# Two tables of the state-space branch swap places in SBUF and in the load queue

### Which function is being tuned?

```python
def encoder_layer(x, h0_re, h0_im, hist, pos0, p):
    h = x + 0.5 * rms_norm(swiglu(rms_norm(x, p["ffn1_pre_g"]), p["ffn1_w_in"], p["ffn1_w_out"]), p["ffn1_post_g"])
    z = rms_norm(h, p["mix_pre_g"])
    proj = z @ p["w_in"] + p["b_in"]
    u_ssm = proj[..., :D_SSM]
    ...
    merged = g_ssm * y_ssm + g_pool * y_pool
    h = h + rms_norm(merged @ p["w_out"], p["mix_post_g"])
    h = h + 0.5 * rms_norm(swiglu(rms_norm(h, p["ffn2_pre_g"]), p["ffn2_w_in"], p["ffn2_w_out"]), p["ffn2_post_g"])

def s5_branch(u, ...):
    v_re = jnp.einsum("btgc,gpc->tbgp", ug, bb_re)
    v_im = jnp.einsum("btgc,gpc->tbgp", ug, bb_im)
    ...
    _, _, s_re, s_im = lax.associative_scan(_complex_scan_combine, (a_re, a_im, v_re, v_im), axis=0)
    y = (jnp.einsum("tbgp,gcp->btgc", s_re, c_re.astype(f32))
         - jnp.einsum("tbgp,gcp->btgc", s_im, c_im.astype(f32)))
```

### Which lines change?

Tables 0 and 2 exchange their places in SBUF and in SyncE's program, and their waits go with the places. Table 0 is now issued between weight units 5 and 6, ahead of u's first return, table 2 behind the second return; table 1 stays behind the first return, table 3 behind weight unit 11.

```diff
--- before.py
+++ after.py
@@ -227,7 +227,7 @@
 
         u_half = [view(x_reg, 512 * i, BW) for i in range(4)]
         ur = [view(x_reg, 2048, 8, K), view(x_reg, 3072, 8, K), view(raw_reg, 0, 8, K), view(raw_reg, 1024, 8, K)]
-        table = [view(big, 12288, T_END), view(ring, 4096, T_END), view(big, 20480, T_END), view(x_reg, 4096, T_END)]
+        table = [view(big, 20480, T_END), view(ring, 4096, T_END), view(big, 12288, T_END), view(x_reg, 4096, T_END)]
         dec, yv = view(tb_, 0, PJ, K), view(tb_, 512, 2, 8 * OWN)
         hw, hfin = view(tb_, 784, 2, PJ, OWN + 1), view(tb_, 928, 2, NPAIR)
         hw_by_half = view(rpost, N, 2 * PJ, 2, OWN)
@@ -1194,12 +1194,12 @@
         def sp_table(sp, j):
 
             if j == 0:
-                sp.wait_ge(pe_block, U_END)
+                sp.wait_ge(t_done, 16)
+                sp.wait_ge(toep_stored, 4 * 128)
             if j == 1:
                 sp.wait_ge(pe_block, U_END)
             if j == 2:
-                sp.wait_ge(t_done, 16)
-                sp.wait_ge(toep_stored, 4 * 128)
+                sp.wait_ge(pe_block, U_END)
             if j == 3:
                 sp.wait_ge(h_own_done, 2)
                 sp.wait_ge(z_own_done, 2 * DT)
@@ -1605,13 +1605,13 @@
                         sp.wait_ge(tables_stored, 48 * 4)
                     sp.dma_start(xres[b][:, m, :], a["x"][b, :, m, :]).then_inc(x_back[b], 16)
             sp_own(sp, 0, 6)
-            sp_table(sp, 2)
+            sp_table(sp, 0)
             sp_own(sp, 6, 8)
             sp_ur(sp, 0)
-            sp_table(sp, 0)
             sp_table(sp, 1)
             sp_own(sp, 8, 9)
             sp_ur(sp, 1)
+            sp_table(sp, 2)
             sp_own(sp, 9, 12)
             sp_table(sp, 3)
             sp_own(sp, 12, 19)
```

### What did one profiled run look like?

The page is one execution under the profiler, slowest core; times in us unless marked ns, Lnnn a source line. Parts: engine busy times, 40 slices in busy tenths (PEclk is TensorE's granted clock), DMA queues, the critical chain, the costliest instruction groups (busy, mean ns, idle before and its releaser), DMA issues.

```text
span 1023.4 us, 14304 instructions; the slowest of 8 cores (1015.0 to 1023.4 us)
## 1 busy us (share of the span) xinstructions
PE 987.8 (97%) x5372; PEld 856.5 (84%) x5372; DVE 605.9 (59%) x1127; ACT 352.2 (34%) x657; POOL 100.6 (10%) x213
## 2 busy tenths in 40 slices
PE   7999999989999999999999999999997989899997
PEld 7888888878888888887888888888886889899997
DVE  1796667885968778664455469965653944222202
ACT  3552342323233333334444456554351012210000
POOL 0000005800000000000001022300426000000000
PEclk7999999999999999999999999999997879899999
DMA  8221323223443534267867876763199839778870
GB/s 262 85 63 43 116 67 111 70 62 95 148 114 108 146 93 117 83 183 189 239 204 223 222 201 200 204 207 113 32 305 255 295 120 311 232 260 283 284 261 22
DMA packets 81189, 169.66 MB, mean 166 GB/s; under 512 B 13280, under 2 KB 27104, under 8 KB 80608
## 3 DMA queue, kind: packets, MB, share of 16 engines
q1 hardware_dynamic: 79392, 166.37, 54.0%
q10 hardware_dynamic: 1728, 2.38, 0.6%
HBM read 147.38 MB, written 23.43 MB: 167 GB/s over the span
## 4 chain that ended last, share of the span: by engine, by line
PE 83%; DVE 7%; POOL 5%; DMA 2%; issue 2%; ACT 1%; SPq 1%; DVEq 0%; POOLq 0%; ACTq 0%
PE bank L399 21%; PE bank L400 20%; PE bank L401 20%; PE bank L1510 8%; PE bank L1536 4%; PE bank L1121 2%; PE bank L1451 1%; PE bank L1420 1%; DMA big_own_sb<-tables_dram 1%; DMA u_dram<-x_reg_sb 1%; PE bank L429 1%; DVE big_parts_sb L733 1%; DVE x_reg_sb L754 1%; PE bank L1945 1%; POOL big_own_sb L492 1%
## 5 line engine op out<-in xcount | busy, mean ns | idle before, releaser
L342 DVE TENSOR_TENSOR ring_parts_sb<-raw_reg_sb,ring_parts_sb 128x512 fp32r<-128x512 f32 x310 | 214.1, 720 | 162.6 <-ACT ring_parts_sb L337 161.9
L399 PE MATMUL bank<-big_parts_sb,ring_parts_sb 128*128 128x512 f32 x692 | 272.0, 393 | 6.2 <-DVE tc_sb L675 3.1
L400 PE MATMUL bank<-big_parts_sb,ring_parts_sb 128*128 128x512 f32 x692 | 270.7, 391 | 0.0
L401 PE MATMUL bank<-big_parts_sb,ring_parts_sb 128*128 128x512 f32 x692 | 270.6, 391 | 0.0
L337 ACT ACTIVATE ring_parts_sb<-raw_reg_sb 128x512 fp32r<-128x512 f32 x310 | 179.2, 623 | 103.0 <-PE bank L401 101.9
L399 PEld LDWEIGHTS bank<-big_parts_sb,ring_parts_sb 128*128 128x128 f32 x692 | 130.8, 189 | 35.6 <-DVE tc_sb L675 4.0
L401 PEld LDWEIGHTS bank<-big_parts_sb,ring_parts_sb 128*128 128x128 f32 x692 | 130.7, 189 | 27.4
L400 PEld LDWEIGHTS bank<-big_parts_sb,ring_parts_sb 128*128 128x128 f32 x692 | 130.7, 189 | 26.7
L399 PE MATMUL bank<-ring_parts_sb 128*128 128x512 f32 x352 | 137.3, 390 | 0.0
L401 PE MATMUL bank<-ring_parts_sb 128*128 128x512 f32 x352 | 137.0, 389 | 0.0
L400 PE MATMUL bank<-ring_parts_sb 128*128 128x512 f32 x352 | 136.9, 389 | 0.0
(11 more groups left out here) (248 smaller groups left out, 880.0 us busy)
## 6 DMA issues: line engine op xcount, KB each, us to landing
big_own_sb<-w_own SPq DMA_DIRECT2D x103, 512.0 KB, 5.3
raw_reg_sb<-w_gv SPq DMA_DIRECT2D x44, 512.0 KB, 4.6
raw_reg_sb<-w_out SPq DMA_DIRECT2D x88, 256.0 KB, 4.0
raw_reg_sb<-hid_dram SPq DMA_DIRECT2D x88, 256.0 KB, 3.3
tables_dram<-x_reg_sb SPq DMA_DIRECT2D x12, 512.0 KB, 6.9
hid_dram<-ta_sb SPq DMA_DIRECT2D x22, 256.0 KB, 5.3
hid_dram<-tb_sb SPq DMA_DIRECT2D x22, 256.0 KB, 5.0
x_reg_sb<-x SPq DMA_DIRECT2D x8, 512.0 KB, 13.0
```

The lines of the kernel that those rows point to most:

```text
L342: tt(w_lo[i], src, w_hi[i].bitcast(F32), ALU.subtract).then_inc(w_ready, 1)
L399: nc.tensor.matmul(out, ll, rh_, start=first, stop=False, skip_group_check=again)
L400: nc.tensor.matmul(out, lh, rh_, start=False, stop=False, skip_group_check=again)
L401: return nc.tensor.matmul(out, lh, rl, start=False, stop=last, skip_group_check=again)
```

### How long did it take before?

| | us |
|---|---|
| median of 3 runs (1024.4 to 1027.76) | 1024.5 |
| the profiled execution | 1025.16 |
| its span, slowest core | 1023.4 |
| spans of the 8 cores | 1015.0 to 1023.4 |
| PE (TensorE) busy | 987.8 (97%) |
| DVE (VectorE) busy | 605.9 (59%) |
| share of the chain that ended last: PE | 83% |
| share of the chain: DVE, DMA | 7%, 2% |

### Did it help?

The edit hardly moved the run time (-0.31%).

The changed kernel takes 1021.26 us (median of 6 runs, 1021.0 to 1021.83), the kernel before 1025.87 us beside it (6 runs, 1023.1 to 1027.76). The ratio is 0.9969, with a 95% interval of 0.9956 to 0.9982: about 3.2 us of 1024.5, between 1.8 and 4.5 us. The medians of the six and six runs alone lie 4.6 us apart, but those of the kernel before spread over 4.7 us, and 16 more executions of it beside the first experiments have a median of 1024.4 us. Executions in which the cores of one die ran at a lower granted clock are left out of all ratios, and of the times given for the experiments. TensorE, VectorE, ScalarE and GpSimd run the same instructions in the same order as before; only SyncE's order of issues differs.

A forecast was written before the change was run, and what follows sets the result against it. TensorE is busy nearly everywhere, but in the state-space branch waits for VectorE, whose chain of four tables waits first for table 0. 6.5 us less about 0.8 gives 5.7: 1018.8 us, range 1016.2 to 1022.5.

The forecast's parts named there:

- the 6.5 us at the head of the sum: Before table 0's product: 4.82 us of TensorE idling gone plus 1.7 from full clock, so VectorE's first multiplication comes earlier.
- the 0.8 that it took off: Charge for late products in the state-space branch: table 2 delayed 0 to 1.5 us, table 3 up to 1 us.
- Table 1 in time: Table 1, now in table 0's place in the queue, should land near 782, against before 788.63, early enough.
- Table 2's risk: Table 2, behind the second return, lands at 795 to 798; TensorE must start by 796 to 798: 0 to 1.5 us delay.
- The way to the slower side: Second return's issues still end at 789, table 2 needs 18 us, its product ends near 810.5; kernel 1028.5 us; slower 0.05.
- What follows passes it on: Behind the state-space branch's tables TensorE works without gaps, so the 5.7 us gain reaches the kernel's time.

### Why was the prediction right in its direction and too large in its size?

**The main cause.** Before, TensorE had to wait for table 0 of the four coefficient tables, and VectorE, which makes one pass per table, waited with it; the change lets the table land early. With the old arrangement kept and only that wait removed (table 0 not loaded) the kernel took 0.9966 of before (0.9956 to 0.9977); the change itself gives 0.9969 (0.9956 to 0.9982). With table 0's issue alone put back behind u's first return, the changed kernel went back to 0.9988 (0.9975 to 1.0001), part of it because VectorE then also waited for table 2's product, 0.62 to 1.72 us on five of the eight cores.

**The step that failed: the 6.5 us at the head of the sum.** The prediction took the idle time of 4.82 us and 1.7 us of slow product from one core and let the kernel gain them, less 0.8. Its 1018.8 us was a gain of 5.7; the measured one is about 3.2 (1.8 to 4.5), at 1021.26 us. The mechanism was right and the term was mis-sized, for two reasons that the runs show: on the mean core it measured 2.62 us of wait and 0.90 of slow product, 3.5 in place of 6.5, and 0.7 of these were lost again.

First, the profiled core was the slowest of its execution and the one that had waited longest. The same wait was 0.91 to 4.82 us on the eight cores, 2.62 on average. The slow product came only with the longer waits: after 0.91 to 1.76 us of idling it took 1.97 us, after 2.34 us 2.73, after 4.82 us 3.68 at a granted clock of 0.50 (1.2 GHz). The stretch from the moment table 0's product was due to the end of VectorE's fourth pass and the copy behind it took 45.0 to 49.9 us before and 44.3 to 44.5 after. So that core gained 5.6 us there and the mean core 2.8. The kernel's time is that of its slowest core, and once the waits are level another core is slowest: core 5 went from 1023.4 to 1015.7 us, but core 0, 1017.7 before, ended the kernel at 1019.2, and in the six executions after the change the slowest was core 0, 4, 7, 2, 6 and 0. Nor is it always core 5 that waits longest: in the execution of the kernel before with GpSimd's pooling windows left out it was core 1, with 4.28 us. Over 16 executions before and 6 after, the slowest core gained 3.1 us and the mean core 1.8.

Second, 0.9 us of the 6.5 on the profiled core, and 0.7 on the mean core, was given back at once. VectorE's first pass, moved earlier, now runs beside GpSimd's arithmetic of the pooling branch's windows: it takes 10.6 to 10.7 us, against 9.7 to 9.8 on the four cores that used to wait longest. With the windows left out of the changed kernel it took 9.7 us again, and the stretch 43.4 us on seven cores. The Trainium skill, "GPSIMD Engine Reference", section "Specifications", has GpSimd's SBUF interfaces shared with VectorE, with contention for VectorE instructions that run in a 2-port mode or have two SBUF inputs. The trace agrees for the second kind: the multiplications of an SBUF operand with a PSUM bank kept their 0.68 us, while the sum of two SBUF operands went from 0.69 to 0.83 and two of the short products from 0.23 to 0.39 and 0.49. The copies of one SBUF operand grew as well, from 0.48 to 0.65 for the two; in which mode they ran no run shows.

For the profiled core the forecast of 5.7 us came close to its measured 5.6 by luck: the 0.8 that it took off stood for late tables, which cost nothing, and the 0.9 that was lost in fact, to GpSimd, was not in the sum.

**Table 1 in time: right.** It was expected near 782 and early enough. On all eight cores its product started when VectorE had freed the banks, 4.64 to 4.65 us after table 0's product started, and not upon the table.

**Table 2's risk: right timing, wrong charge.** The second return was expected to be issued by 783, and table 2 to be in use at 796 to 798. The returns' issues ended between 779.1 and 784.0, and its product started at 794.4 to 798.6, with waits of up to 1.88 us, table 3's with up to 2.12. The prediction charged 0.8 us for the two tables. The price was 0: with table 2 not loaded, all these waits were gone and the stretch stayed at 44.37 us, the time at 0.9967 of before. They are hidden behind VectorE's passes of 10.9 and 11.1 us, on one core with only 0.25 us to spare. The way to the slower side, returns still blocked until 789, did not occur in this order; with table 0's issue put back, where table 2 was issued at 785.8 to 789.1 instead of 779.2 to 784.1, VectorE did wait for its product on five cores.

**"What follows passes it on": nearly.** In the profiled executions the mean core gained 2.8 us in the stretch and 2.5 in its span. Behind the stretch, TensorE now waits for y (the branch's result, which goes through DRAM) to return on half of the cores, 0.83 to 2.09 us, before on two, 0.62 and 0.70. The chain of waits after, core 0, shows where that comes from (start, duration, what):

```profile
829.11 8.82 DMA y_dram<-tb_sb
...
841.83 3.47 DMA ring_own_sb<-y_dram
```

A store of 68 KB took 8.82 us with five weight units of 512 KB issued just ahead of it. From the end of the stretch to the products behind y's return the mean core took 21.6 us before and 21.3 after, these waits included (0.2 and 0.7 us of them). What paid for them was TensorE's clock in between: without the waits it took 21.4 us before and 20.6 after, at a granted clock of 0.84 and 0.89 on the mean core. Two cores after, without a wait, core 4 and core 1:

```profile
core 4: us, PE busy (x), PEclk, DMA share, GB/s
821.15:844.14 22.99, 22.99 (x159) 0.78 0.66 173
...
core 1: us, PE busy (x), PEclk, DMA share, GB/s
823.36:843.10 19.74, 19.74 (x158) 0.91 0.69 175
```

The same work took 23.0 us at 0.78, 21.4 to 21.6 at 0.84, 19.7 to 19.9 at 0.91 and, on one core, 19.4 at 1.00, before and after alike. Whether the change raised the clock or these executions merely differ, no run shows.

### What carries over to other kernels?

Where every core runs the same program and the slowest sets the time, read a wait on all cores before pricing its removal: here the slowest core gained 5.6 us in the stretch and the mean core 2.8, and the kernel 3.2 (1.8 to 4.5), nearer to the mean core's. A load moved behind others cost nothing here as long as its product was done before the bottleneck engine asked for it, so compare its landing with that engine's schedule, not with the waits of the engine in front. Work that starts earlier may come to run beside something it used to miss; look at what the other engines do in its new place.

### What did the runs show of the hardware?

Two engines slowed each other without a semaphore between them: a GpSimd copy of 128x2 elements took 1.12 us beside VectorE's scans and 0.19 us when VectorE was idle, and VectorE's pass of 9.7 us took 10.7 while GpSimd worked on the pooling windows. SyncE's eight issues of a 1 MB return took 15.4 to 17.5 us over the cores with two tables of 2 MB issued just ahead of them, 10.2 to 11.8 us with one, and 16.0 to 18.4 us when the second was put back. And idling had a second price at TensorE, if it was long enough: in the kernel before, the 32 matmuls of table 0 took 1.97 us after up to 1.76 us of idle time, 2.73 after 2.34, and 3.4 to 3.68 after 2.9 us or more. It is no fixed function of the idle time: with table 0's issue put back they took 1.97 us after 2.41 us and 2.46 after 2.57. On core 5 the granted clock was 0.50 in table 0's product of 3.68 us and 1.00 in table 2's of 1.97.
